# Seven block products over the whole contraction, with four weight slots in a ring

### What is the reference?

```python
z = x @ w_in                      # fox q,k,v; forget gate; band q,k,v; swa q,k,v; mem q; gate (2048 columns)
logf = log_sigmoid(ff + b_f)
sq, sk = rope(sq, pos), rope(sk, pos)
mk, mv = split(mem @ w_mem_kv)    # 256 memory tokens
outs = (fox(fq, fk, fv, logf),    # 4 heads, causal with forget gates
        band(bq, bk, bv, rel),    # 4 heads, chunk band with relative bias
        swa(sq, sk, sv, sinks),   # 4 query heads, 2 key heads, window of 128
        cross(mq, mk, mv))        # 4 heads into memory
y = (concat(outs) * silu(gate)) @ w_out
x = layer_norm(ALPHA * x + y)     # also returned: all keys, values and logf
```

### What does the change do?

All 16 chunks now go through the seven products (8 + 8), and the plain part `d1`, `d2` is gone. The form of the sums differs: `s3 = a11 - a21`, `s2 = a22 - s3`, `s1 = s2 + a11`, `s4 = a12 - s2`, each written over a block of `WR`. The high and low parts of the seven blocks lie in four slots, used in turn over all pairs of a layer, so a block is made once the product four places earlier has run. The bank of each product is fixed, only `p1` is copied out by ScalarE, and VectorE adds seven times per pair in place of eight. Head 0 of each layer is done as four plain tiles (`first_head`), so a layer has 23 pairs in place of 24 and two more plain tiles. A head's mix stands behind the second product of the next pair. In the fox and band heads ScalarE does the scaling of the probabilities and the copies of their transposes, which VectorE did. The loads of a pair come in four pieces of 512 KB. The attention outputs come back in three loads.

```diff
-KS = 5
-KF = KC - 2 * KS
-HEAD_PAIRS = 2 * 2 * GH - 1
-BLOCKS = ["s1", "s3", "a11", "d1", "a12", "d2", "s2", "s4", "a22"]
-PRODUCTS = ["p1", "p2", "c11", "p5", "p7", "p6", "c22", "std12", "p3", "std21", "p4"]
-TAKEN = ["c11", "u2", "v7", "w", "v5", "c22", "c12", "c21"]
+KS = KC // 2
+HEAD_PAIRS = 2 * (2 * GH - 1)
+BLOCKS = ["a11", "s3", "s2", "a12", "s1", "s4", "a22"]
+PRODUCTS = ["p1", "p7", "p6", "p2", "p5", "p3", "p4"]
+TAKEN = ["u2", "u3", "c11", "c22", "u4", "c12", "c21"]
+SLOTS = 4
...
+        def slot(p, name):
+            i, at = p % SW_PAIRS, BLOCKS.index(name)
+            if i == SW_PAIRS - 1 and name == "a22":
+                at = BLOCKS.index("s1")
+            return (len(BLOCKS) * i + at) % SLOTS
...
+                pe.wait_ge(b_lo, made(p, "a11"))
+                if first:
+                    pe.wait_ge(zf[0], l * (LT // 2) + C0 // 2 + 1)
+                else:
+                    pe.wait_ge(c_out, taken(p - 1, "u4"))
+                product("p1", weight_block(p, "a11"), x_block(UPPER, 0))
+                hook("p1")
+                pe.wait_ge(b_lo, made(p, "s3"))
...
+                product("p7", weight_block(p, "s3"), x_diff("t3"))
+                hook("p7")
+                pe.wait_ge(b_lo, made(p, "s2"))
+                if not first:
+                    pe.wait_ge(c_out, taken(p - 1, "c12"))
+                product("p6", weight_block(p, "s2"), x_diff("t2"))
+                hook("p6")
+                pe.wait_ge(b_lo, made(p, "a12"))
+                if not first:
+                    pe.wait_ge(c_out, taken(p - 1, "c21"))
+                product("p2", weight_block(p, "a12"), x_block(LOWER, 0))
...
+                pe.wait_ge(b_lo, made(p, "s1"))
+                pe.wait_ge(c_copy, p + 1)
+                product("p5", weight_block(p, "s1"), x_diff("t1"))
+                pe.wait_ge(b_lo, made(p, "s4"))
+                pe.wait_ge(c_out, taken(p, "u2"))
+                product("p3", weight_block(p, "s4"), x_block(LOWER, 1))
+                pe.wait_ge(b_lo, made(p, "a22"))
                 pe.wait_ge(c_out, taken(p, "c11"))
+                product("p4", weight_block(p, "a22"), x_diff("t4"))
...
+                two_tiles(l, a, {"p7": last_mix})
+                two_tiles(l, b, {"p7": all_scores, "p4": all_probs})
...
             def block_hi(p, name):
+                i, at, l = p % SW_PAIRS, BLOCKS.index(name), p // SW_PAIRS
...
+                    act.wait_ge(b_pe, len(PRODUCTS) * p + at - SLOTS + 1)
...
             def head(g, l, i, u, vu, kl):
                 a, b = pairs_of(l, i)
+                after_head(i - 1, l, u - 1, a, KT, vu)
+                k_lo(kl, TOK, g.cached)
+                take_product(a, "c21", GA)
...
+                block_lo(b, "a12")
                 weight_sum(b, "s1")
+                block_lo(b, "s1")
+                weight_sum(b, "s4")
+                soft_in(g, u, l, i % GH, places=range(2))
+                block_lo(b, "s4")
+                soft_in(g, u, l, i % GH, places=range(2, NT))
                 take_product(b, "u2")
+                take_product(b, "u3", GA)
+                block_lo(b, "a22")
+                dve.wait_ge(o_v, 16 * (vu + 1))
+                take_product(b, "c11", VT)
+                invert_sums(u)
                 weight_sum(b + 1, "s3")
+                take_product(b, "c22", GA)
+                take_product(b, "u4", VT)
+                block_lo(b + 1, "a11")
+                block_lo(b + 1, "s3")
+                weight_sum(b + 1, "s2")
+                take_product(b, "c12", VT)
+                block_lo(b + 1, "s2")
+                take_product(b, "c21", GA)
```

More of the change, by code:

```diff
@@ L458, in x_piece, with weight_block @@
-        def x_piece(i):
-            rows, h = ((UPPER, 0), (UPPER, 1), (LOWER, 1), (LOWER, 0))[i]
-            hi_part = TH[:, i, :, :] if i < 2 else (XH, XL)[i - 2][:, UPPER, half(1)]
+        BACK = OY[:, UPPER, half(1)]
+        def slot(p, name):
[3 more added lines that the diff above has]
+            return (len(BLOCKS) * i + at) % SLOTS
+        def weight_block(p, name):
+            at = slice(KS * slot(p, name), KS * (slot(p, name) + 1))
+            return WHB[:, at, :], WLB[:, at, :]
@@ new lines, in weight_source, with x_piece @@
+        def weight_source(name):
+            s, rows = {"a11": (0, UPPER), "s1": (0, UPPER), "a12": (0, LOWER), "s4": (0, LOWER), "a21": (1, UPPER),
+                       "s3": (1, UPPER), "s2": (1, UPPER), "a22": (1, LOWER)}[name]
+            return WR[:, s, rows, :]
+        def x_piece(name):
+            rows, h = {"t3": (UPPER, 1), "t2": (UPPER, 0), "t1": (LOWER, 1), "t4": (LOWER, 0)}[name]
+            hi_part = {"t3": TX[:, 0, :, :], "t2": TX[:, 1, :, :], "t1": XH[:, UPPER, half(1)],
+                       "t4": XL[:, UPPER, half(1)]}[name]
@@ L523, in load_pair, with load @@
             def load_pair(l, i):
-                p, row, rest = l * SW_PAIRS + i, l * WT + H_ROWS + 2 * (i + 1), slice(KF, KC)
+                p, row = l * SW_PAIRS + i, l * WT + H_ROWS + 2 * (i + 2)
+                def load(s, rows, done):
+                    sp.dma_start(WR[:, s, rows, :], wt[row + s][:, rows, :]).then_inc(done[s], 16)
                 if i == 0:
[L527 to L531, removed]
-                    return
[L533 to L538, removed]
+                    sp.wait_ge(lo, l * LT + FIRST_TILES - 1)
+                    load(0, UPPER, raw_u)
+                    sp.wait_ge(lo, l * LT + FIRST_TILES)
+                    load(1, UPPER, raw_u)
+                    load(1, LOWER, raw_l)
+                    load(0, LOWER, raw_l)
+                    return
+                sp.wait_ge(b_lo, made(p - 1, "s1"))
+                load(0, UPPER, raw_u)
+                sp.wait_ge(w_sum, summed_up(p - 1, "s4"))
+                load(1, UPPER, raw_u)
+                sp.wait_ge(b_lo, made(p - 1, "s4"))
+                load(0, LOWER, raw_l)
+                sp.wait_ge(b_lo, made(p - 1, "a22"))
+                load(1, LOWER, raw_l)
             for l in range(DEPTH):
@@ L543, in _ @@
                     load_pair(l, i)
-                sp.wait_ge(b_lo, made((l + 1) * SW_PAIRS - 1, "a22"))
-                load_weights(0, 1, l * LT + C0, l * WT + LAST_ROWS)
+                for s, name in ((0, "s4"), (1, "a22")):
+                    sp.wait_ge(b_lo, made((l + 1) * SW_PAIRS - 1, name))
+                    sp.dma_start(WR[:, s, :, :], wt[l * WT + LAST_ROWS + s]).then_inc(raw[s], 16)
                 for h in range(2):
@@ L613, in out_tile @@
                 pe.wait_ge(zf[s], free)
-                early = range(KC - 1)
-                order = [(i, k) for i in range(3) for k in early] + [(i, KC - 1) for i in range(3)]
+                order = [(i, k) for i in range(3) for k in range(KC - 1)] + [(i, KC - 1) for i in range(3)]
                 for at, (i, k) in enumerate(order):
@@ L708, in mix, with product @@
                 mm.then_inc(pv, 1)
[L710 to L717, removed]
+            def product(name, weights, tokens):
+                out, (w_hi, w_lo), (x_hi, x_lo) = bank(name), weights, tokens
+                for k in range(KS):
+                    for i, (w, x) in enumerate(((w_hi, x_hi), (w_lo, x_hi), (w_hi, x_lo))):
+                        mm = pe.matmul(out, w[:, k, :], x[:, k, :], start=(k == 0 and i == 0),
+                                       stop=(k == KS - 1 and i == 2))
                 mm.then_inc(b_pe, 1)
             def two_tiles(l, p, after={}):
+                first = p % SW_PAIRS == 0
                 def hook(name):
@@ L727, in x_block @@
                     return XH[:, rows, half(h)], XL[:, rows, half(h)]
[L729 to L761, removed]
+                def x_diff(name):
+                    if first:
+                        pe.wait_ge(x_tlo, token_sum(l, name))
+                    return x_piece(name)[1:]
@@ new lines, in two_tiles, with first_head @@
+                pe.wait_ge(c_out, taken(p, "u2"))
+                product("p3", weight_block(p, "s4"), x_block(LOWER, 1))
+                hook("p3")
+                pe.wait_ge(b_lo, made(p, "a22"))
+                pe.wait_ge(c_out, taken(p, "c11"))
+                product("p4", weight_block(p, "a22"), x_diff("t4"))
+                hook("p4")
+            def first_head(l, u, kl):
+                n, m = l * LT + MEM_TILES, l * (LT // 2) + MEM_TILES // 2 + 1
+                for j in range(3):
+                    gemm(n, m, j)
+                pe.wait_ge(k_low, kl + 1)
+                pe.wait_ge(zf[1], m + 1)
+                scores(FOX, u, fl=l + 1)
+                gemm(n, m, 3)
+                turn_probs(FOX, u)
+                pe.wait_ge(zf[0], m + 2)
+                turn_v()
@@ L972, in _ @@
                     pe.wait_ge(zf[s], l * (LT // 2) + MEM_TILES // 2 + 1)
-                for gi, g in enumerate((FOX, BAND)):
-                    for h in range(GH):
-                        i = GH * gi + h
```

(252 more changed lines are left out.)

793 lines of the change are left out of this document (278 added, 515 removed).

### What did one profiled run look like?

How to read it: one execution, slowest core, us unless ns; L and a number is a source line. 1 busy time by engine, 2 the same in 40 slices (tenths; PEclk the granted TensorE clock), 3 DMA queues, 4 the chain that set the end, 5 groups by cost and what they waited for, 6 DMA issues and landing times.

```text
span 1925.5 us, 37513 instructions
## 1 busy us (share of the span) xinstructions
PE 1888.2 (98%) x15088; PEld 1865.3 (97%) x15088; DVE 1436.6 (75%) x2437; ACT 890.1 (46%) x1559; POOL 154.0 (8%) x283
## 2 busy tenths in 40 slices
PE   7999999999999999999999999999999999999996
PEld 6999999999999999999999999999999999999996
DVE  6987777777777775787887777777777767767776
ACT  6453443343445445544574433434434444464444
POOL 0010100000000101000001000000000000100000
PEclk9999999999999999999999999999999999999998
DMA  8633333333322325555664333333223233436563
GB/s 304 218 101 111 125 107 123 124 123 99 114 100 97 115 81 205 212 202 198 219 224 136 106 111 106 117 117 109 90 99 120 97 103 106 156 137 219 187 216 138
DMA packets 72005, 273.08 MB, mean 142 GB/s; under 512 B 10168, under 2 KB 20032, under 8 KB 60048
## 3 DMA queue, kind: packets, MB, share of 16 engines
q1 hardware_dynamic: 44720, 202.12, 30.9%
q0 software_dynamic: 16704, 54.61, 7.9%
q10 hardware_dynamic: 10432, 14.29, 2.0%
HBM read 238.10 MB, written 35.50 MB: 142 GB/s over the span
## 4 chain that ended last, share of the span: by engine, by line
PE 89%; DVE 5%; ACT 2%; DMA 2%; issue 1%; SPq 0%; ACTq 0%; POOL 0%; DVEq 0%; POOLq 0%
PE GB L716 52%; PE GB L627 19%; PE GB L568 4%; PE AB L698 3%; PE AB L656 3%; PE GB L950 3%; PE AB L667 2%; PE GB L583 1%; DMA WR<-in_wt 1%; ACT S L1040 1%; DVE WL L1527 1%; ACT WH L1083 1%; PE AB L703 1%; DVE XL L2120 0%; PE AB L683 0%
## 5 line engine op out<-in xcount | busy, mean ns | idle before, releaser
L716 PE MATMUL GB<-XH,WH 128*128 128x272 f32 x2112 | 614.6, 291 | 0.0
L716 PE MATMUL GB<-XH,WL 128*128 128x272 f32 x2112 | 607.6, 288 | 0.0
L716 PE MATMUL GB<-XL,WH 128*128 128x272 f32 x1872 | 538.2, 288 | 0.0
L1083 ACT CAST WH<-WR 128x640 fp32r<-128x640 f32 (+1 forms) x336 | 250.7, 758 | 350.0 <-DVE WR L1657 216.4
L716 PEld LDWEIGHTS GB<-XH,WH 128*128 128x128 f32 x2112 | 397.7, 188 | 1.9
L716 PEld LDWEIGHTS GB<-XH,WL 128*128 128x128 f32 x2112 | 397.6, 188 | 0.0
L716 PEld LDWEIGHTS GB<-XL,WH 128*128 128x128 f32 x1872 | 351.5, 188 | 0.0
L1671 DVE TENSOR_TENSOR WL<-WR,WH 128x640 fp32r<-128x640 f32 (+1 forms) x336 | 286.6, 857 | 44.0 <-ACT WH L1083 43.0
L1011 ACT CAST WH<-WR 128x2048 fp32r<-128x2048 f32 x88 | 167.8, 1907 | 193.0 <-PE GB L627 155.2
L1527 DVE TENSOR_TENSOR WL<-WR,WH 128x2048 fp32r<-128x2048 f32 x88 | 201.5, 2291 | 62.3 <-ACT WH L1011 61.9
L716 PE MATMUL GB<-TLOW,WH 128*128 128x272 f32 x720 | 207.6, 288 | 0.0
(11 more groups left out here) (288 smaller groups left out, 3023.0 us busy)
## 6 DMA issues: line engine op xcount, KB each, us to landing
WR<-in_wt SPq DMA_DIRECT2D x88, 1024.0 KB, 4.8
WR<-in_wt SPq DMA_DIRECT2D x96, 640.0 KB, 5.2
WR<-in_wt SPq DMA_DIRECT2D x96, 384.0 KB, 3.1
XR<-out POOLq DMA_DIRECT2D x64, 136.0 KB, 2.8
out<-OY ACTq DMA_DIRECT2D x24, 272.0 KB, 2.2
out<-OY ACTq DMA_DIRECT2D x8, 544.0 KB, 5.9
out<-KT POOLq DMA_DIRECT2D x16, 272.0 KB, 3.0
out<-VT POOLq DMA_DIRECT2D x16, 272.0 KB, 3.0
```

The costliest lines, as they stand in the source:

```text
L716: mm = pe.matmul(out, w[:, k, :], x[:, k, :], start=(start and k == 0 and i == 0), stop=(stop and k == chunks - 1 and i == 2))
L1083: act.copy(weight_block(name)[0], weight_source(p, name)).then_inc(b_hi, 1)
```

### How long did it take before?

| | |
|---|---|
| time, median of 3 runs | 1929.53 us (1929.09 to 1930.07) |
| span of the profiled execution | 1925.5 us |
| TensorE busy | 1888.2 us (98%), 15088 matmuls |
| VectorE busy | 1436.6 us (75%) |
| ScalarE busy | 890.1 us (46%) |
| GpSimd busy | 154.0 us (8%) |
| DMA, mean | 142 GB/s |
| mean granted TensorE clock | 0.996 |

### What was expected?

The prediction took TensorE, busy 98% of the span, to bound the kernel, so the number of matmuls sets the end: 1929.5 - 48 (fewer matmuls) + 6 (new waits) = 1887 us, between 1876 and 1908 us.

### Did it help?

New time over old: 0.987, so faster.

The kernel takes 1904.47 us (1903.95 to 1905.27, 4 runs) against 1929.31 us before (1928.79 to 1930.07, 4 runs): ratio 0.987, 95% interval 0.9856 to 0.9884, 25 us less.

The account below looks back on a forecast made before the run.

Parts of the forecast that it names:

- the term for new waits: Over the whole kernel: 6 us of new waits counted, added to the time after the matmul saving.
- 384 matmuls at 0.126 us: On TensorE: 8496 matmuls before, 8112 after; the 384 that go are worth 48 us.
- the rivals, loads, the ring of slots and ScalarE by itself: Late pairs, short-low-parts run: if waits come from these, less than 5 us of them go; no chance given.
- VectorE's load in the late pairs: Later pairs: nothing pays for VectorE's added work, so it goes from 70% busy to about 80%.
- a lag of some us: VectorE's order of work: a lag of some us in the pairs that also rotate and do a softmax.
- VectorE's added work: Per pair: larger lower parts and sums, one addition of 0.44 us fewer, about 2 us more.
- TensorE idles at most half a microsecond in 100 us: Body of the kernel before: TensorE idles half a microsecond at most in 100 us windows, busy 98% of the span.
- ScalarE's taking the scaling and the copies: Fox and band heads: scalings and copies go to ScalarE, about 4 us per head of two pairs, paying for VectorE's additions.
- 3 to 4 us left over per head: Heads: following the order of VectorE's work, 3 to 4 us are left over.
- The forecast's way to a slower kernel: All 46 pairs: VectorE's queue runs behind the ring, TensorE waits over 1 us in each, near 1940 us; slower 0.07.

### Why was the prediction right, and which term was off?

The predicted 1887 us had a range of 1876 to 1908 us, and the kernel took 1904.5 us, inside the range by 3.5 us on its slow side. The direction and the mechanism held; the gain is 25 us where 42 us had been counted, because the term for new waits, 6 us, was three times too small.

**The cause of the gain: fewer matmuls on a bound TensorE.** The forecast took 48 us, 384 matmuls at 0.126 us. That held. With the same number of matmuls left out of the kernel before and nothing else changed, the time fell by 39 us, while TensorE's waits grew by 7 us and a stretch at half clock cost about 3 us; and in the kernel after, with VectorE's work in the late pairs cut, it was 51 us below the kernel before.

**What ate half of it: VectorE's in-order queue in the late pairs.** The forecast allowed 6 us for new waits. They are 18.7 us (23.9 against 5.2 us outside the start), almost all in the nine pairs of each layer behind the fox and band heads, the late pairs. The granted clock was 0.50 from 34.9 to 38.1 us and from 543.5 to 546.7 us, at about 3 us of cost for the two; before it was 1.00 in both stretches. 48.4 - 18.7 - 3 = 27 us against the 25 us measured; 2 us are not placed. With VectorE computing a quarter of each low part in the late pairs, the kernel took 1879.67 us and the waits were back at 5.1 us. That shows the place; the rivals, loads, the ring of slots and ScalarE by itself, were unchanged there and cost nothing visible. With the low parts cut only in the four pairs that rotate and start a softmax the kernel took 1896.58 us: these pairs carry about 8 of the 25 us, and the rest is spread over the others. Not all new waits come from added work: with the matmuls alone left out of the kernel before, 7 us of them came with no work added anywhere.

**The step that was mis-sized.** The forecast took VectorE's load in the late pairs as a busy share, 70% rising to about 80%, and found "a lag of some us". The busy share was well forecast: 189.10 of 230 us, 82%, after 74% before. It left out the time in which VectorE stands still behind an instruction that waits. Each of a pair's weight sums goes to ScalarE for a cast and comes back for the low part, and where nothing stands between, VectorE idles 1.17 us. That was 27.4 us in the stretch, against 12.5 us before, so work and these waits filled 94% of it. With the second weight sum moved ahead of the first low part, and no work taken away, the waits for casts fell to 8.9 us and the time to 1889.62 us. It is the sum that counts: work and waits for casts filled 79% of the stretch in the kernel before, 80% with the low parts cut (the waits alone still 30.7 us), 88% with the weight sum moved and 94% in the kernel after, and TensorE's waits over the span were 5.2, 5.1, 12.2 and 23.9 us. The Trainium skill, Perfetto Trace Analysis, "Identifying the Most-Contended Engine", takes occupancy, the share of time spent executing, to find the bottleneck engine, and calls it for VectorE a fair measure of how close it is to its limit. Here the trace differs: at 82% VectorE was the engine that TensorE waited for. The Trainium skill, Perfetto Trace Analysis, "Tensor Engine Instruction (MATMUL, LD_WEIGHTS)", calls VectorE's and ScalarE's queues strictly first in, first out. Here the trace agrees: the independent sum started only when its place in the queue had come.

**Two figures that do not come out.** The forecast put VectorE's added work at about 2 us per pair, from 2688 more elements at 1219 ns per 1024 and one addition of 0.44 us fewer. These figures make 2.8 us. Block by block, the rows of the two kernels make 2.1 us: 7 low parts of 1.23 us, 4 sums of 1.22 us and 7 additions of 0.44 us, against 7 of 0.82 us, 2 of 0.95 us, 4 of 0.82 us and 8 of 0.44 us. So the 2 us was right, though not by the working given. And that TensorE idles at most half a microsecond in 100 us was read in the first layer; from 1600 to 1700 us, among the late pairs of the second, it idled 0.84 us in the kernel before.

**The fox and band heads.** The forecast said that ScalarE's taking the scaling and the copies, about 4 us per head, pays for VectorE's larger blocks, with 3 to 4 us left over per head. In the kernel after only the first head done in pairs waits, 1.4 us in each layer. With that work back on VectorE, it was busy 47 us longer, 2.9 us per head, and the kernel took 1916.14 us, 12 us more. Three waits of 2.8 us together then stood between 170 and 500 us, all in fox heads: there the room was less than 2.9 us, in the band heads at least 2.9 us. So the 3 to 4 us were too many for the fox heads, and for the band heads the run does not settle them; the 4 us of work came out as 2.9.

**The other side.** The forecast's way to a slower kernel had VectorE behind in every one of the 46 pairs. It was not: a head's 168 matmuls ran in 21.30 us without a wait.

### What carries over to other kernels?

Count for an in-order engine not only its busy time, but also the idle time in front of each instruction that waits for a result it has just handed to another engine; put independent work in between, and the busy share can stay as it is while the time falls. When a bound engine gets less work, look for the stretch where its suppliers have the least room: the gain is whole where they have room and is lost where they have none. Moving a wait is not removing it, and two waits that merge into a longer one can cost more through the clock.

### What did the runs show of the hardware that was not expected?

A wait of TensorE can cost more than its length, and not every time. In the kernel after, TensorE stood idle 2.76 us before 541.75 us; after that the granted clock was half. Windows of TensorE's line of products (us, busy of PE, clock, DMA share, GB/s):

```profile
530.00:538.00 8.00, 8.00 (x66) 1.00 0.07 27
543.50:546.50 3.00, 3.00 (x14) 0.50 0.17 38
547.00:550.00 3.00, 3.00 (x27) 1.00 0.72 235
```

14 matmuls in 3 us at 1.2 GHz, against 27 at 2.4 GHz. Three more waits of that length, 2.76 to 2.77 us before 677.89, 1470.04 and 1605.87 us, were not followed by it. Windows behind them, from the same view:

```profile
679.50:683.00 3.50, 3.50 (x28) 1.00 0.26 85
...
1471.50:1475.00 3.50, 3.36 (x27) 1.00 0.21 66
...
1607.50:1611.00 3.50, 3.50 (x28) 1.00 0.27 92
```

With ScalarE's scaling put ahead of its casts there were four waits of about 4.1 us. After three of them the granted clock was half for over 9 us, after the first for some 3 us. Windows of TensorE in that run:

```profile
551.80:555.00 3.20, 3.20 (x18) 0.52 0.34 123
688.40:698.00 9.60, 8.93 (x39) 0.50 0.42 143
1483.70:1493.40 9.70, 8.05 (x35) 0.50 0.50 172
1623.60:1633.40 9.80, 8.33 (x36) 0.50 0.46 156
```

That kernel lost 14 us though its waits were only 2 us longer in sum. Why the same wait is followed by the half clock once and not three times, these runs do not show. The Trainium skill, TensorE: Matmul & The Clock Gate, "What's actually happening", says that the throttled state is the default and activity releases it. The rows agree: the clock was half behind the waits, and whole again while TensorE went on working.
